# Recurrent mixer: block inverse by outer products, value projection as three products of rounded and remaining parts

## The edit

The loop over columns of the inverse is turned round: where step t formed column t from all earlier ones (a product of t x t elements and a reduction), step s now adds the outer product of column s of the inverse and row s of the system to all later columns. The value projection is split: ScalarE copies weights and inputs to the rounded type, VectorE subtracts to get the remainders, and TensorE forms high x high, high x low and low x high in place of one fp32 product. The order of its four results changes from tokens first to columns first, the two remaining queries are formed at other steps of the loop, and the product for the bonus is formed after the loop and after the value projection, since it now lies in `xT`, which holds the rounded inputs until then.

```diff
--- before.py
+++ after.py
@@ -86,6 +86,8 @@
         self.stage_semaphores = []
         self.stage = 1
         self.x = ctx.enter_context(nc.sbuf_tensor("x", [P, TC, D], F32))
+        with ExitStack() as rounded:
+            self.xT_r = rounded.enter_context(nc.sbuf_tensor("xT_r", [P, KC, T], F32R))
         self.xT = ctx.enter_context(nc.sbuf_tensor("xT", [P, KC, T], F32))
         self.ident = ctx.enter_context(nc.sbuf_tensor("ident", [P, P], F32))
         self.cols = ctx.enter_context(nc.sbuf_tensor("cols", [P, NCOLS], F32))
@@ -2155,6 +2157,15 @@
         def sem(name):
             return c.semaphore(f"w_{name}")
 
+        rounded = {}
+        with ExitStack() as under:
+            for i, n, used in ((0, 4, True), (4, 6, False), (10, 2, True), (12, 1, False), (13, 1, True), (14, 1, False),
+                               (15, 1, True), (16, 3, False), (19, 1, True)):
+                tile = under.enter_context(nc.sbuf_tensor(f"w_rounded_{i}", [P, n * UNIT], F32R))
+                if used:
+                    rounded[i] = tile
+        with ExitStack() as under:
+            w_v_raw = under.enter_context(nc.sbuf_tensor("w_v_raw", [P, 4 * UNIT], F32))
         arena = sb("arena", [P, 22 * UNIT])
 
         def unit(i, n=1):
@@ -2194,7 +2205,11 @@
             return slice(CH * j + SUB, CH * (j + 1))
 
         w_k, w_r = (unit(i, 4).rearrange("p (k n) -> p k n", k=KC) for i in (0, 4))
-        w_v = w_k
+        w_v = w_v_raw[:, :].rearrange("p (k n) -> p k n", k=KC)
+        w_v_lo = rounded[0][:, :].rearrange("p (k n) -> p k n", k=KC)
+        w_v_hi = [[tile.rearrange("p (k n) -> p k n", k=4) for tile in pair] for pair in (
+            (rounded[10][:, 0:UNIT], rounded[10][:, UNIT:2 * UNIT]), (rounded[15][:, :], rounded[19][:, :]))]
+        xv_hi, xv_lo = c.xT_r, rounded[13][:, :].rearrange("p (k t) -> p k t", k=KC)
         gram = unit(4, 3).rearrange("p (g c h t) -> p g c h t", g=3, c=TC, h=RH)
         G_QB, G_AK, G_QK = range(3)
         inv = blocks_of(7)
@@ -2208,7 +2223,8 @@
         right = unit(10, 2).rearrange("p (c h n) -> p c h n", c=TC, h=RH)
         xs = {MIX_W: feat(8), MIX_A: feat(9), MIX_K: feat(8), MIX_G: feat(9), MIX_R: feat(14), MIX_V: feat(13)}
         v, g, keep = tok(9), tok(12), feat(12)
-        xx = k_factor = prod = feat(15)
+        xx = k_factor = feat(15)
+        prod = c.xT[:, :, :]
         crossed = unit(15).rearrange("p (m i n) -> p m i n", m=4, i=4)
         kT, bT, kk = feat(16), feat(17), feat(19)
         a, sig, run, w_inv = feat(17), feat(18), feat(18), feat(18)
@@ -2248,6 +2264,7 @@
         g_la_done, g_done, g_taken = sem("g_la_done"), sem("g_done"), sem("g_taken")
         sig_taken, a_taken = sem("sig_taken"), sem("a_taken")
         k_done, k_read, r_done, v_done, v_taken = (sem(n) for n in ("k_done", "k_read", "r_done", "v_done", "v_taken"))
+        wv_high, wv_low, xv_high, xv_low_done = (sem(n) for n in ("wv_high", "wv_low", "xv_high", "xv_low_done"))
         factor_ready = sem("factor_ready")
         keep_ready, run_ready, w_incl_ready, w_inv_ready, aw_ready, rk_ready = (sem(n) for n in (
             "keep_ready", "run_ready", "w_incl_ready", "w_inv_ready", "aw_ready", "rk_ready"))
@@ -2475,10 +2492,17 @@
 
                 pe.wait_ge(mixed, 4)
                 for i in range(2 * TC):
-                    pe.wait_ge(v_in[i % 2], 16)
+                    half, tc = divmod(i, TC)
+                    pe.wait_ge(xv_low_done, 1)
+                    pe.wait_ge(wv_low, 4 * half + 4)
                     pe.wait_ge(ab_taken, i + 1)
-                    matmuls(nc, later(i), [xs[MIX_V][:, q, (i // 2) * P:(i // 2 + 1) * P] for q in range(KC)],
-                            [w_v[:, q, (i % 2) * BANK:(i % 2 + 1) * BANK] for q in range(KC)]).then_inc(v_done, 1)
+                    cols, t = slice(half * BANK, (half + 1) * BANK), slice(tc * P, (tc + 1) * P)
+                    for q in range(KC):
+                        high = w_v_hi[half][q // 4][:, q % 4, :]
+                        for n, (x, w) in enumerate(((xv_hi, high), (xv_hi, w_v_lo[:, q, cols]), (xv_lo, high))):
+                            ins = nc.tensor.matmul(later(i), x[:, q, t], w, start=q == 0 and n == 0,
+                                                   stop=q == KC - 1 and n == 2)
+                    ins.then_inc(v_done, 1)
 
                 for n in range(0, GRAMS, 2):
                     tc, b = divmod(n // 2, 4)
@@ -2726,6 +2750,21 @@
                 for i in range(4):
                     act.wait_ge(g_done, i + 1)
                     nc.scalar.activation(half_row(g, i), c.banks[:, BANKS_G[i], :], ACT.Copy).then_inc(g_taken, 1)
+                def high_v(half, q):
+                    nc.scalar.activation(w_v_hi[half][q // 4][:, q % 4:q % 4 + 2, :],
+                                         w_v[:, q:q + 2, half * BANK:(half + 1) * BANK], ACT.Copy).then_inc(wv_high, 1)
+
+                act.wait_ge(v_in[0], 16)
+                for q in range(0, KC, 2):
+                    high_v(0, q)
+                act.wait_ge(mixed, 4)
+                nc.scalar.activation(xv_hi[:, :, :], xs[MIX_V], ACT.Copy).then_inc(xv_high, 1)
+                act.wait_ge(v_in[1], 16)
+                act.wait_ge(k_read, 4)
+                for q in range(0, KC, 2):
+                    if q == 4:
+                        act.wait_ge(chained, 4)
+                    high_v(1, q)
                 for n in range(4):
                     r, par = divmod(n, 2)
                     act.wait_ge(ab_done, r + 1)
@@ -2734,7 +2773,8 @@
                                          ACT.Copy).then_inc(ab_taken, 1)
                 for i in range(4):
                     act.wait_ge(v_done, i + 1)
-                    nc.scalar.activation(half_row(v, i), later(i), ACT.Copy).then_inc(v_taken, 1)
+                    nc.scalar.activation(v[:, i % TC, (i // TC) * BANK:(i // TC + 1) * BANK], later(i),
+                                         ACT.Copy).then_inc(v_taken, 1)
                 for n in range(GRAMS):
                     act.wait_ge(gram_done, n // 2 + 1)
                     nc.scalar.activation(unit_heads(n),
@@ -2871,22 +2911,38 @@
                     vec.tensor_tensor(s, s, c.banks[:, BANKS_R[b], :].rearrange("p (a t) -> p a t", a=2),
                                       ALU.mult).then_inc(q_ready, 1)
 
+                def low_v(half, q):
+                    dve.wait_ge(wv_high, 4 * half + q // 2 + 1)
+                    at = w_v[:, q:q + 2, half * BANK:(half + 1) * BANK]
+                    vec.tensor_tensor(w_v_lo[:, q:q + 2, half * BANK:(half + 1) * BANK], at,
+                                      w_v_hi[half][q // 4][:, q % 4:q % 4 + 2, :], ALU.subtract).then_inc(wv_low, 1)
+
+                for q in range(0, KC, 2):
+                    low_v(0, q)
+                dve.wait_ge(xv_high, 1)
+                vec.tensor_tensor(xv_lo, xs[MIX_V], xv_hi[:, :, :], ALU.subtract).then_inc(xv_low_done, 1)
                 query(0)
+                for q in range(0, KC, 2):
+                    low_v(1, q)
                 query(1)
                 dve.wait_ge(a_back, 16)
                 dve.wait_ge(sys_ready, 2)
-                for t in range(1, SUB):
-                    w = work[:, 0:t * t].rearrange("p (j s) -> p j s", j=t)
-                    chain(dve, vec.tensor_tensor(w, sys_x[:, 0:t, 0:t],
-                                                 sys_a[:, 0:t, t].unsqueeze(1).to_broadcast([P, t, t]), ALU.mult))
-                    chain(dve, vec.tensor_reduce(sys_x[:, 0:t, t], w, AX.X, ALU.add))
-                    if t == 2:
+                for s in range(SUB - 1):
+                    known, open_cols = s + 1, SUB - 1 - s
+                    w = work[:, 0:known * open_cols].rearrange("p (r t) -> p r t", r=known)
+                    x = sys_x[:, 0:known, s + 1:SUB]
+                    chain(dve, vec.tensor_tensor(w, sys_x[:, 0:known, s].unsqueeze(2).to_broadcast([P, known, open_cols]),
+                                                 sys_a[:, s, s + 1:SUB].unsqueeze(1).to_broadcast([P, known, open_cols]),
+                                                 ALU.mult))
+                    chain(dve, vec.tensor_tensor(x, x, w, ALU.add))
+                    if s == 4:
                         query(2)
-                    if t == 8:
+                    if s == 14:
                         query(3)
-                        dve.wait_ge(q_ready, 4)
-                        vec.tensor_tensor(prod, ar[:, :, 1, :], kT, ALU.mult).then_inc(prod_ready, 1)
                 dve.nop().then_inc(solved, 1)
+                dve.wait_ge(q_ready, 4)
+                dve.wait_ge(v_done, 4)
+                vec.tensor_tensor(prod, ar[:, :, 1, :], kT, ALU.mult).then_inc(prod_ready, 1)
 
                 dve.wait_ge(bonus_done, 1)
                 for m in range(8):
```

## The computation

```python
def _wkv7_scan(r, w, k, v, kk, kka):
    ...
    def step(S, inp):
        r_t, w_t, k_t, v_t, kk_t, kka_t = inp
        sa = jnp.einsum('bhvk,bhk->bhv', S, -kk_t)
        S = (S * w_t[:, :, None, :] + sa[..., None] * kka_t[:, :, None, :]
             + v_t[..., None] * k_t[:, :, None, :])
        y = jnp.einsum('bhvk,bhk->bhv', S, r_t)
        return S, y
...
def _rwkv7_mixer(h, mu, w_rkv, w0, ...):
    ...
    xx = jnp.pad(h, ((0, 0), (1, 0), (0, 0)))[:, :-1] - h
    xs = h[None] + xx[None] * mu[:, None, None, :]
    rkv = jnp.einsum('pbtd,pde->pbte', xs[:3], w_rkv)
    r, k, v = rkv[0], rkv[1], rkv[2]
    ...
    y = _wkv7_scan(r_h, heads(decay), k_h, v_h, kk, kk * heads(a).astype(f32))
    ...
    bonus = jnp.sum(r_h * k_h * r_k.astype(f32), axis=-1, keepdims=True) * v_h
    y = (y + bonus.reshape(bsz, seq, d)) * g.astype(f32)
    return y.astype(h.dtype) @ w_o, v_first
```

## Baseline

| what | us |
|---|---|
| time, median of 3 (lowest to highest) | 2014.81 (2013.95 to 2019.12) |
| the profiled execution's own time, and its span | 2018.26, 2016.5 |
| busy in the span: TensorE, VectorE, ScalarE | 1795.5, 775.8, 485.7 |
| value projection on TensorE | 1646.9 to 1674.4 of the span |
| solve loop on VectorE | 1643.6 to 1691.6 |
| TensorE's last product before its idle time, and the end of ScalarE's copy of it | 1694.8, 1695.5 |
| TensorE at the block products `own` | from 1702.1 |
| a remainder of 1024 columns on VectorE (feed-forward stage, line 2083), mean of 64 | 1.22 |

### Profiler output for the unedited kernel

How to read it: one execution, slowest core, us unless ns; L and a number is a source line. 1 busy time by engine, 2 the same in 40 slices (tenths; PEclk the granted TensorE clock), 3 DMA queues, 4 the chain that set the end, 5 groups by cost and what they waited for, 6 DMA issues and landing times. The chain is left out here.

```text
span 2016.5 us, 28741 instructions
## 1 busy us (share of the span) xinstructions
PE 1795.5 (89%) x11490; PEld 1106.5 (55%) x11490; DVE 775.8 (38%) x1339; ACT 485.7 (24%) x778; POOL 191.1 (9%) x141
## 2 busy tenths in 40 slices
PE   7887999988888898898889889979997998888996
PEld 6664333333333333333333468868996776847996
DVE  7925211111111111111111365835555566435555
ACT  4522100000000000000000245434441303124442
POOL 4420000000000000000000235320000105100000
PEclk9998999999999999999999999999999998888998
DMA  7343899999999999999999565357424312126530
GB/s 264 139 167 154 353 426 428 428 428 427 428 428 428 427 428 428 428 427 428 428 428 427 226 239 200 126 169 274 182 84 132 136 51 85 44 73 261 206 127 32
DMA packets 104401, 554.14 MB, mean 275 GB/s; under 512 B 17377, under 2 KB 27618, under 8 KB 78898
## 3 DMA queue, kind: packets, MB, share of 16 engines
q1 hardware_dynamic: 104338, 553.26, 67.8%
HBM read 551.15 MB, written 2.10 MB: 274 GB/s over the span
## 5 line engine op out<-in xcount | busy, mean ns | idle before, releaser
L1149 PE MATMUL banks<-front,xsT 128*64 128x512 f32 x2048 | 459.2, 598 | 42.6 <-DMA front<-in_w_up 42.1
L1149 PEld LDWEIGHTS banks<-front,xsT 128*64 128x64 f32 x2048 | 143.0, 137 | 351.1 <-issue 264.2
L1324 DVE TENSOR_SCALAR glu<-banks 128x512 f32<-128x512 f32 x32 | 22.1, 691 | 658.0 <-PE banks L1156 658.0
L1187 PE MATMUL banks<-front,hT 128*64 128x512 f32 x1024 | 230.2, 603 | 22.0 <-ACT hT L1240 22.0
L1187 PEld LDWEIGHTS banks<-front,hT 128*64 128x64 f32 x1024 | 71.5, 138 | 158.6 <-issue 130.5
L1998 PE MATMUL banks<-f_xT_hi,f_w_hi 128*128 128x256 f32 x512 | 146.4, 286 | 4.8 <-DVE f_w_lo L2083 4.8
L1998 PE MATMUL banks<-f_xT_lo,f_w_hi 128*128 128x256 f32 x512 | 146.2, 286 | 0.0
L1998 PE MATMUL banks<-f_xT_hi,f_w_lo 128*128 128x256 f32 x512 | 146.2, 286 | 0.0
L1236 ACT ACTIVATE sig<-glu 128x512 f32<-128x512 f32 x32 | 20.1, 629 | 495.9 <-DVE glu L1324 495.9
L321 PE MATMUL banks<-w_arena 128*128 128x256 f32 (+1 forms) x400 | 118.9, 458 | 6.2 <-ACT w_arena L2789 3.9
L1998 PEld LDWEIGHTS banks<-f_xT_hi,f_w_hi 128*128 128x128 f32 x512 | 99.7, 195 | 8.0 <-DVE f_w_lo L2083 6.2
(11 more groups left out here) (413 smaller groups left out, 2701.7 us busy)
## 6 DMA issues: line engine op xcount, KB each, us to landing
front<-in_w_up SPq DMA_DIRECT2D x128, 2048.0 KB, 24.8
front<-in_w_down SPq DMA_DIRECT2D x64, 2048.0 KB, 20.4
ring<-in_ffn_w SPq DMA_DIRECT2D x30, 2048.0 KB, 8.8
m_raw<-in_w_in SPq DMA_DIRECT2D x7, 2048.0 KB, 8.7
ring<-in_sgu_in SPq DMA_DIRECT2D x7, 2048.0 KB, 7.5
w_arena<-in_w_rkv SPq DMA_DIRECT2D x6, 2048.0 KB, 13.4
ring<-in_sgu_out SPq DMA_DIRECT2D x4, 2048.0 KB, 7.5
m_raw<-in_w_out SPq DMA_DIRECT2D x2, 2048.0 KB, 7.7
```

Source lines behind the costliest of these rows:

```text
L1149: ins = nc.tensor.matmul(c.banks[CAP * h:CAP * (h + 1), bank, :], xsT[:, k, :], up_slot[k // 2][:, o:o + BANK], start=k == 0, stop=False)
L1187: ins = nc.tensor.matmul(c.banks[CAP * h:CAP * (h + 1), DOWN, :], hT[:, at:at + CAP], down_slot[half][:, o:o + BANK], start=k == 0, stop=k ...
L1324: v.tensor_scalar(glu[:, :], c.banks[:, GLU, :], LIMIT, None, ALU.min).then_inc(glu_ready, 1)
```

## A guess before measuring

The prediction took two chains, the inverse's and TensorE's own, to bound the start of the block products. Starting them 12.1 us earlier, plus 1 us at the first of them, gave a total of 13 us: 2001.8 us, range 1997.5 to 2007.5.

## On the chip

New time over old: 0.9951, so close to no change.

| | before | after |
|---|---|---|
| median of 7 (lowest to highest), us | 2018.44 (2013.95 to 2019.8) | 2006.89 (2004.95 to 2011.88) |
| ratio after to before, 95% interval | | 0.9951 (0.9941 to 0.9962) |
| the same two kernels compared once more, on another occasion | 2020.69 (10 runs) | 2007.57 (5 runs), ratio 0.9938 (0.9924 to 0.9952) |
| profiled execution: its own time, its span | 2018.26, 2016.5 | 2011.88, 2010.2 |

The kernel became faster by 0.49% in the first comparison (9.9 us of 2018.44, interval 7.7 to 11.9) and by 0.62% in the second (12.5 us of 2020.69, interval 9.7 to 15.4). The medians alone differ by 11.6 and 13.1 us.

What follows compares the result with a forecast made beforehand.

Steps and rivals of the forecast that it cites:

- The two chains: Ahead of the block products: the inverse arrives last, TensorE's chain ends almost together with it, so both must shrink.
- the sign: Whole kernel: faster 0.9, same 0.06, slower 0.04.
- The value projection: TensorE's chain: 96 rounded products take about 22.1 us instead of 27.6 us in fp32, 5.5 us less.
- The way to end slower: Value projection: rounded products at half clock, 0.46 us each, 44 us for 96, time about 2024 us; slower given 0.04.
- The loop: VectorE's solve: 62 operations of at most 256 elements, under 41 us, likely near 31; inverse back about 1686, ahead of TensorE.
- The roundings and remainders: VectorE ahead of the loop: about 12 us against 11.91 us of idle; a small spill only eats slack.
- The start of the block products: TensorE starts them at 1690.0 rather than 1702.1, 12.1 us earlier.
- The clock: First block products took 6.23 us after the idle, second round 3.71; with the idle gone, 1 us counted as gained.
- the level: Whole kernel: 2001.8 us predicted, range 1997.5 to 2007.5, with a total gain of 13 us.

## Review

### Why the prediction was right in its mechanism and wrong in its level

**The main cause.** The kernel is faster because two chains that meet at the block products (the products of TensorE that form the solution from the inverse) both became shorter: the inverse's (VectorE's loop, 48 us before and 24.5 us after, with its trip through DRAM) and TensorE's own (the value projection, 27.6 us before and 22.5 us after). Before, the inverse came last and TensorE idled 7.27 us for it; after, TensorE's own chain comes last, and the block products start 11.4 us earlier, counted from the gate's product, which stands just ahead of everything that changed. Neither part does it alone: the new loop alone came to 0.9985 of the time before, and to 0.9965 (7.1 us) once the loads that had come forward with it were held back; the split projection alone came to 1.0013, with TensorE idle for 13.67 us. Together they gave 0.9951 and 0.9938 in two comparisons.

**The two chains.** The prediction said that the inverse arrives last, that TensorE's chain stands right behind it, and that both must shrink. That was right, and the runs with one part each show it. So was the sign, which it gave 0.9: both intervals lie below 1. In size the change is small; at a threshold of 2% the forecast 0.65% and the measured 0.49% would both be called the same time.

**The value projection, forecast at 22.1 us for 96 rounded products,** took 22.5 us. A price read from another stage with the same shape and type held within 2%. The way to end slower that the prediction named, rounded products at half clock and 44 us for 96, did not occur: the granted clock beside them was 1.00.

**The loop, forecast at about 31 us and under 41,** took 24.5 us. The step was mis-sized by the price of an element: 0.61 us for 256 elements came from an operation that read a column at a stride of 32 elements; the new operations of 256 elements took 0.42 us. They read rows and repeat each element of a column; that the stride makes the price is likely, but no run changes it alone. It did not change the sum, as the inverse was no longer last.

**The roundings and remainders, forecast at 12 us in VectorE's idle time,** took 11.5 us, and the loop still found 3.15 us of idle time ahead of it. ScalarE's roundings were done ahead of their use.

**The start of the block products, forecast 12.1 us earlier,** came 11.4 us earlier in the first profile of the changed kernel and 9.9 us in the second. The forecast carried the rest of TensorE's chain over unchanged. In the first profile the projection took 0.4 us more than forecast and TensorE waited 0.45 us among the transposes behind the Gram products; in the second, besides, the bonus and the value Grams (the products of the masked Gram matrix with the values) took 4.36 and 6.15 us at granted clocks of 0.81 and 0.61, where the kernel before took 3.64 and 5.50 us.

**The clock, forecast to give back 1 us at the first block products.** Without the idle stretch they took 3.71 us instead of 6.23 us, but the second round took 6.26 us instead of 3.71 us: the low clock only came later. The transposes behind them took 1.97 us instead of 3.57 us. Together that is about 1.6 us, near what was counted, but not where it was expected. In the second profile of the changed kernel, where the second round took 5.38 us, it is 2.5 us. From the kernel before, then from the changed one, first and second round of block products and the transposes (granted clock, DMA share and GB/s last; a clock of 1.0 is 2.4 GHz and 0.5 is 1.2 GHz, and what lies between is a stretch with some of both):

```profile
1702.10:1708.30 6.20, 6.20 (x66) 6.03 (x68) 0.00 (x0) 1.79 (x3) 3.39 (x2) 0.58 0.99 387
1716.20:1719.90 3.70, 3.70 (x68) 3.53 (x68) 0.00 (x0) 2.39 (x4) 3.42 (x3) 1.00 0.02 4
1727.60:1731.20 3.60, 3.60 (x20) 3.25 (x20) 0.00 (x0) 2.39 (x4) 0.00 (x0) 0.53 0.01 2
```
```profile
1697.50:1701.20 3.70, 3.69 (x66) 3.52 (x68) 0.00 (x0) 1.79 (x3) 3.56 (x2) 1.00 0.02 4
1709.80:1716.00 6.20, 6.20 (x68) 6.03 (x67) 0.00 (x0) 2.39 (x4) 3.64 (x2) 0.58 0.00 0
1723.80:1726.00 2.20, 2.20 (x28) 2.03 (x28) 0.00 (x0) 2.08 (x5) 0.00 (x0) 1.00 0.02 7
```

**The step that failed: the level, and two terms of the sum.** The predicted 2001.8 us was 13 us taken off 2014.81 us, the median of three runs. Over seven runs the kernel before has a median of 2018.44 us, over 29 others 2018.41 us and over ten later ones 2020.69 us: the base was low by 3.6 us or more. The changed kernel's 2006.89 us lies 5.1 us above the forecast, of which 3.6 us are the base; the other 1.5 us are the gain, 11.55 us by the medians instead of 13. The gain was forecast at 0.65% (13 of 2014.81) and measured at 0.49% (0.38 to 0.59), which excludes the forecast, and at 0.62% (0.48 to 0.76), which does not.

Of the sum's two terms neither came out in size: the earlier start of the block products was counted at 12.1 us and measured at 11.4 and 9.9 us, and what lies behind that start was counted at 1 us and measured at 1.9 and 2.7 us. That the two together gave 13.3 and 12.6 us from the gate's product to the program's last final-norm instruction, close to 13, is luck, as the errors cancel.

Why the whole program gained less than the stage in the first comparison (9.9 us by the ratio) is in part open. Single executions scatter ahead of the change: among eight profiled ones the recurrent stage's first product began anywhere from 1554.0 to 1561.3 us, over instructions that are the same in all. And every figure of the stage is a difference to the one profile of the kernel before: in all seven comparisons the stage's gain was larger than the program's, by 0.1 to 3.4 us, so that one execution may have had a long stage. A base of three runs with a spread of 5 us can't carry a range of 10 us around a gain of 13.

**What the prediction did not see.** The loads behind the inverse in the DMA queue come forward with it, and GpSimd's masks of the Gram matrices come forward with TensorE's Gram products. In the changed kernel both collisions were mild (0.45 us of waiting at the transposes, and masks that start 5 us after the loop's end). With one part alone, or with a still shorter projection, they took back much of the gain: 2.67 us of waiting in the Gram products with the new loop alone, and some 12 us of a stretched loop with only one of the three products of the projection.

### What to carry to other kernels

Where two chains end within a few microseconds at one wait, price both and take the later one after the change; a part that shortens one of them alone may be worth nothing. When a chain gets shorter, list what was queued behind it (loads on the same DMA queue, work of another engine) and ask what it will now run beside. Count a gain from an instruction just ahead of the change, not from the program's start, and take the base from as many runs as its spread asks for.

### What the runs showed of the hardware

A GpSimd operation can hold up a VectorE operation for nearly its whole length. With six masks of 128 x 1024 on GpSimd falling into the solve loop (the changed kernel with one of the three products), six VectorE operations of 192 to 231 elements took 2.4 to 2.5 us instead of 0.4 us; with the masks held until after the loop none took over 0.7 us, and the kernel went from 0.9976 of the time before to 0.9919. The Trainium skill ("SBUF — State Buffer", Who interferes with whom) states that a VectorE instruction with two SBUF inputs contends with a GpSimd instruction that reads SBUF, over a port pair that is an exclusive lock. The traces agree: all the stretched operations have two inputs in SBUF, while the loop's reductions, with one input, were not stretched (in the kernel before 0.91 us for 729 elements ahead of the masks, 1.16 us for 961 beside them). The price was about 2 us, most of a mask of 2.3 to 2.4 us, where one operation follows the other at once, for a short operation (0.4 to 2.4 us) as for a long one (2.29 to 4.48 us). It was about 1 us where a reduction of 1 us stood between: with the split projection alone a product of 784 elements took 2.63 us, against 1.57 us in the kernel before.

TensorE can wait with no semaphore in sight while data loads fill the DMA engines. With the new loop alone it waited 2.67 us inside the Gram products while 2 MB of weights were on their way (the DMA engines' share was 0.99); with the loads held back 0.5 us was left. In both traces TensorE went on 1.5 us after a transfer of 16 KB on the instruction queue had ended, and beside the loads that transfer ended 2.2 us later. So the wait was very likely for instructions that stood behind the data. The Trainium skill ("Runtime: NRT & Kernel Launch", Instruction fetch mechanics) calls the cost of crossing a block of instructions mostly hidden. Beside a load of 2 MB it was not hidden here, by these records, and the measurement decides.

The granted clock of a group of products did not carry over from one kernel to the next. The same 64 block products took 6.2 us at a clock of 0.58 in the first round before, where TensorE had idled 7.27 us, and again in the second round after, where it had waited only 0.36 us at a time for VectorE. The second round before stood behind the same waits of 0.36 us and ran at 1.00. Nor did the idle time begin it: in the kernel before the clock was already 0.70 over the value Grams ahead of the idle time. What sets the moment of the fall is not shown.
